# Output projection of a decoder layer: order of weight loads, a third product bank, sample products in a row, 22 early gate/up products, and a shorter reciprocal root

## The chip, the cores and the metric

The kernel runs on the 8 NeuronCores of one Trainium2 chip, each core with its own part of the batch and the same program; no core waits for another. The time of a run is that of the slowest core, in microseconds (us) on the device. TensorE is called PE here, VectorE DVE, ScalarE ACT, GpSimd POOL; SyncE issues the DMA transfers of this kernel.

## What is computed

One layer of a decoder trunk for a prompt of 2048 tokens and 128 sample tokens on each core (16 sequences of 8), model width 1024. The part that matters:

```python
merged = sigmoid(z_ga) * (y_pool @ w_a) + sigmoid(z_gb) * (y_hgrn @ w_b)
x = layer_norm(ALPHA * x + g1 * (merged @ w_out), ln1_g, ln1_b)   # first norm
h = x * (1 + sc2) + sh2
ffn = (silu(h @ w_gate) * (h @ w_up)) @ w_down
x = layer_norm(ALPHA * x + g2 * ffn, ln2_g, ln2_b)                # second norm
```

`g1`, `sc2`, `sh2`, `g2` are one vector for the prompt and one for each of the 16 sample sequences. D_FF is 2816, that is 22 blocks of 128.

## The kernel before

Activations are held transposed, 128 channels on the partitions, 8 blocks deep, tokens along the free dimension. The tokens form five tiles (`TILES`): four of 512 prompt tokens (tiles 0 to 3) and the sample tile 4 of 128. Weights arrive as float32 in two staging buffers (SyncE, `load_to`, L1390), are cast to bfloat16 by ACT (`cast_to`, L737) or by POOL, and live in six slots (`WBF`), used in turn: a slot is free when the products that read the block in it are done (`freed`). The kernel is written as one hand-ordered program for each engine, tied together by semaphores; a queue works strictly in its order.

The stage with the output projection is written in steps. In step `o` below 40 PE makes output product `o`, that is block `j = o % 8` of tile `o // 8`: 8 matmuls (`mm8`, L437) into PSUM bank `o % 2`, once product `o - 2` has been evicted (semaphore `xo`). DVE evicts it (`evict`): it multiplies by `g1` and adds to the residual tile `XR`, in one instruction of 512 columns on a prompt tile and in two of 128 columns on the sample tile. The residual tile is loaded by `load_xr`; three buffers serve five tiles, and tiles 3 and 4 are loaded after the spills of tiles 0 and 1. Both the `a` and the `b` products of the stage before ("halves", 80 in number, `mg`) are added by POOL into `MRG` (`mrg`, 40 in all), and the first output product waits for all 40.

The first norm works on tile `ti` in later steps (`ln_steps`, `LAGS[0]` = 3, 6, 4, 7):

- ACT, step 8·ti + k: for block k a bfloat16 copy and a square (L885, L886), together "squares k" below
- PE, step 8·ti + k + 3: their column sums, matmuls of one column (L660) into bank 4; at k = 0 PE first waits at L656 for the variance of the tile before (`lnv`), as bank 4 is used by all
- DVE, step 8·ti + 11: the small operations, on 4 columns (1 on the sample tile): mean, variance (`lnv`), reciprocal root, and a split into three bfloat16 parts (`lnc`, the last at L1251)
- PE, step 8·ti + 13: the broadcast of mean and root to all partitions (L669), banks 6 and 7
- DVE, steps 8·ti + 14 to 17: four pieces, each subtracts the mean and multiplies by the root on two blocks (two instructions of 128x1024)
- ACT, one step later each: the scale and shift into `HT` (L893), the input of the gate and up products; POOL then applies the norm's own scale (L1375), and SyncE spills the tile (`spill`, after `xa`). On the sample tile DVE makes its part of `HT` at once after the fourth piece.

A gate/up product `f` is a block `u` of 22 and a tile `ti` (`FO[f]`): 16 matmuls into the two banks of set `FSET[f]` (banks 2s and 2s + 1); ACT takes the gate half through Silu (`gate`, L900), DVE multiplies by the up half (`gate_mul`). There are 110. The first `NEARLY` of them are made within the steps, on two bank sets only; the others use four. After them comes the down projection (22 matmuls of L715 a product, 40 products in four banks) with the second norm, by the same `ln_part` code and with `LAGS[1]` = 1, 3, 2, 4; its last tile is the sample tile.

The order of SyncE's loads around the stage: the four blocks of `w_out` (`wo`), a wait for the last `a` half, residual tile 0, gate/up blocks 0 and 1, a wait for the last half, residual tiles 1 and 2, blocks 2 and 3, then the spills with further loads between them.

## Time and profile before

| | |
|---|---|
| time, median of 3 runs (lowest, highest) | 1376.54 us (1375.53, 1379.08) |
| profiled execution: its own time | 1374.47 us |
| profiled execution: span of its slowest core | 1372.9 us (all cores: 1359.9 to 1372.9) |
| mean granted TensorE clock of the cores | 0.948 to 0.954 |
| busy in the span: PE, DVE, ACT, POOL | 1193.0, 730.4, 550.1, 232.7 us |
| stage of the output projection | 706 to 875 us of the span |
| gate/up products after it, down projection | 875 to 1143 us, 1144 to 1373 us |

The profiled execution is that of one core, the slowest. Its own time holds the span and what lies around it. "Busy" is the time in which an engine had an instruction in work; a matmul at the lower clock is busy for longer, so a busy share alone does not tell how much was done. The granted clock is 1.00 at 2.4 GHz and 0.50 at 1.2 GHz; a window between has both. L numbers are lines of the kernel before.

### The profile page before, as it was taken

How to read it: one execution, taken by the hardware profiler on the slowest of the kernel's cores; microseconds unless marked ns; L12 is line 12 of the kernel's file. 1: busy time of each engine (PE TensorE's matmuls, PEld its weight loads, DVE VectorE, ACT ScalarE, POOL GpSimd, SP SyncE). 2: the span in 40 equal slices, each digit the busy share in tenths (PEclk: the TensorE clock that was granted, in tenths of full speed). 3: DMA queues.
4: the chain of work that ended last, by engine and by line, in shares of the span. 5: the costliest groups of instructions: out<-in, count | busy, mean ns of one | idle time of the engine just before them, and what ended most of it. 6: DMA issues, size and time to landing. Idle time of an engine off the chain costs nothing.

```text
span 1372.9 us, 27151 instructions; the slowest of 8 cores (1359.9 to 1372.9 us)
## 1 busy us (share of the span) xinstructions
PE 1193.0 (87%) x8920; PEld 643.1 (47%) x8920; DVE 730.4 (53%) x1507; ACT 550.1 (40%) x906; POOL 232.7 (17%) x192
## 2 busy tenths in 40 slices
PE   1457999999999998888988869999999998899984
PEld 0124556565565555443434444544444443444443
DVE  0465888888887886686536665321221221143355
ACT  4224554554545544341146545232322323432333
POOL 0012433333333333005421211100000000000000
PEclk9878999999999998898999979999999999999995
DMA  8952456474564644526884335141221115603212
GB/s 278 313 187 80 128 172 204 136 219 136 164 202 138 212 148 159 157 80 211 280 296 149 123 124 170 52 148 62 69 85 62 64 43 168 236 13 123 78 62 77
DMA packets 80134, 199.34 MB, mean 145 GB/s; under 512 B 5120, under 2 KB 29824, under 8 KB 69248
## 3 DMA queue, kind: packets, MB, share of 16 engines
q1 hardware_dynamic: 80000, 197.61, 44.2%
q8 instruction: 77, 1.26, 0.4%
q14 instruction: 57, 0.47, 0.1%
HBM read 152.21 MB, written 45.38 MB: 144 GB/s over the span
## 4 chain that ended last, share of the span: by engine, by line
PE 73%; DVE 8%; issue 7%; DMA 6%; ACT 4%; DVEq 0%; POOL 0%; SPq 0%; ACTq 0%; POOLq 0%
PE PS L437 54%; PE PS L715 10%; DVE arena L932 4%; PE PS L623 3%; DMA arena<-wd 2%; DVE arena L933 2%; DMA arena<-wada 2%; DVE arena L938 1%; DMA arena<-xT 1%; PE PS L669 1%; PE PS L534 1%; DMA arena<-win 1%; ACT arena L737 1%; PE PS L660 1%; PE PS L483 1%
## 5 line engine op out<-in xcount | busy, mean ns | idle before, releaser
L437 PE MATMUL PS<-arena 128*128 128x512 bf16 (+1 forms) x4320 | 855.8, 356 | 60.2 <-DVE arena L938 24.3
L437 PEld LDWEIGHTS PS<-arena 128*128 128x128 bf16 x4320 | 387.2, 100 | 465.9 <-issue 101.4
L932 DVE TENSOR_TENSOR arena<-arena,PS 128x512 bf16<-128x512 f32 (+3 forms) x230 | 174.2, 763 | 248.8 <-PE PS L437 220.6
L933 DVE SCALAR_TENSOR_TENSOR arena<-PS,arena 128x512 f32<-128x512 f32 (+2 forms) x146 | 97.8, 684 | 177.0 <-PE PS L715 102.5
L933 DVE SCALAR_TENSOR_TENSOR arena<-arena,PS 128x128 f32<-128x128 f32 (+1 forms) x336 | 135.6, 408 | 90.7 <-PE PS L483 38.6
L715 PE MATMUL PS<-arena 128*128 128x512 bf16 (+1 forms) x880 | 176.6, 361 | 1.3 <-DVE arena L932 0.7
L900 ACT ACTIVATE arena<-PS 128x512 f32<-128x512 f32 (+1 forms) x110 | 58.3, 532 | 209.3 <-PE PS L437 208.5
L737 ACT ACTIVATE arena<-arena 128x2048 bf16<-128x2048 f32 (+2 forms) x64 | 100.2, 1572 | 102.8 <-DMA arena<-wma 47.3
L715 PEld LDWEIGHTS PS<-arena 128*128 128x128 bf16 x880 | 81.0, 103 | 81.7 <-issue 7.9
L885 ACT ACTIVATE arena<-arena 128x512 bf16<-128x512 f32 (+1 forms) x80 | 44.8, 560 | 146.6 <-DVE arena L933 124.8
L1334 POOL TENSOR_TENSOR arena<-arena 128x512 bf16<-128x512 bf16 (+1 forms) x40 | 42.7, 1067 | 343.6 <-DVE arena L933 343.6
L932 DVE TENSOR_TENSOR arena<-arena 128x17 f32<-128x17 f32 (+11 forms) x236 | 83.4, 354 | 19.0 <-POOL arena L1375 1.2
L933 DVE SCALAR_TENSOR_TENSOR arena<-arena 128x512 bf16<-128x512 f32 (+4 forms) x154 | 75.9, 514 | 23.7 <-ACT arena L808 16.7
L1350 POOL CAST arena<-arena 128x2048 bf16<-128x2048 f32 (+1 forms) x48 | 79.5, 1656 | 5.1 <-POOL arena L1350 2.9
L989 DVE TENSOR_TENSOR_SCAN arena<-arena 128x512 f32<-128x512 f32 (+1 forms) x40 | 63.0, 1576 | 12.5 <-ACT arena L786 12.4
L623 PE MATMUL PS<-arena 128*128 128x128 bf16 x1088 | 67.5, 219 | 0.0
L793 ACT ACTIVATE arena<-PS 128x512 f32<-128x512 f32 (+1 forms) x80 | 42.4, 531 | 59.9 <-PE PS L437 59.9
L623 PEld LDWEIGHTS PS<-arena 128*128 128x128 bf16 x1088 | 61.7, 98 | 0.5
L660 PE MATMUL PS<-arena 128*128 128x1 bf16 x544 | 26.8, 164 | 32.6 <-ACT arena L885 29.3
L932 DVE TENSOR_TENSOR arena<-PS,arena 128x512 bf16<-128x512 f32 (+3 forms) x80 | 33.2, 415 | 36.7 <-PE PS L447 26.6
L1375 POOL TENSOR_SCALAR arena<-arena 128x512 f32<-128x512 f32 (+1 forms) x40 | 27.8, 704 | 139.7 <-ACT arena L893 118.2
L660 PEld LDWEIGHTS PS<-arena 128*128 128x128 bf16 x544 | 25.1, 98 | 50.5 <-issue 39.3
(71 smaller groups left out, 800.1 us busy)
## 6 DMA issues: line engine op xcount, KB each, us to landing
arena<-wada SPq DMA_DIRECT2D x24, 1024.0 KB, 8.5
arena<-wgu SPq DMA_DIRECT2D x22, 1024.0 KB, 5.7
arena<-win SPq DMA_DIRECT2D x18, 1024.0 KB, 7.8
arena<-gates SPq DMA_DIRECT2D x16, 1088.0 KB, 10.3
arena<-xT SPq DMA_DIRECT2D x8, 2048.0 KB, 15.2
gates<-arena SPq DMA_DIRECT2D x64, 256.0 KB, 6.1
arena<-wd SPq DMA_DIRECT2D x16, 704.0 KB, 4.8
arena<-wmb SPq DMA_DIRECT2D x16, 512.0 KB, 4.8
```

What stands on the lines that cost most here:

```text
L437: i = e.matmul(out, lhsT=wv[:, k, col:col + 128], rhs=act[:, k, c0:c0 + n], start=k == 0, stop=k == kc - 1)
L623: m = e.matmul(bk[:, ti * 128:(ti + 1) * 128], lhsT=UT[:, k, c0 + ti * 128:c0 + (ti + 1) * 128], rhs=vo[:, k, 0:128], start=k == 0, stop=k ...
L660: i = e.matmul(PS[4][:, 4 * z_ + tt:4 * z_ + tt + 1], lhsT=ring_[2 * (m % 4) + z_][:, tt * 128:(tt + 1) * 128], rhs=ONESB[:, 0:1], start=k ...
L715: i = e.matmul(PS[d % 4][:, :n], lhsT=wv[:, kc % 11, :], rhs=AT[kc][ti], start=kc == 0, stop=kc == 21)
L737: e.activation(out=wslot(w)[:, :nel], in_=STG[stg_slot[w]][:, :nel], func=AF.Copy).then_inc(s["cast"], 1)
L885: e.activation(out=ring_[2 * (m % 4)][:, :n], in_=X[:, k, :n], func=AF.Copy).then_inc(s["rbq"], 1)
L900: e.activation(out=TF[f % 2][:, :n], in_=PS[2 * FSET[f]][:, :n], func=AF.Silu).then_inc(s["fs"], 1)
L932: TT = lambda out, in0, in1, op: e.tensor_tensor(out=out, in0=in0, in1=in1, op=op)
L933: STT = lambda out, in0, sc, in1, op0, op1: e.scalar_tensor_tensor(out=out, in0=in0, scalar=sc, in1=in1, op0=op0, op1=op1)
L989: e.tensor_tensor_scan(out=P[:, :n], data0=E[:, :n], data1=F[:, :n], initial=1.0, op0=ALU.max, op1=ALU.mult).then_inc(s["pp"], 1)
L1334: e.tensor_tensor(out=c3(Q2[i % 2][:, :n]), in0=c3(QD[i % 3][:, :n]), in1=RP[i % 2][:, 0:nch].unsqueeze(2).to_broadcast([128, nch, n // nc ...
L1350: e.tensor_copy(out=wslot(w)[:, :nel], in_=STG[stg_slot[w]][:, :nel]).then_inc(s["cast"], 1)
```

## The change

- The output products use three banks, 0, 1 and 5, in turn (`OBANK`); product `o` waits for the eviction of `o - 3` (`OWAIT`).
- Each product waits for its own block of `w_out` and no longer for the fourth; residual tile 0 is issued by SyncE after the second block instead of the fourth, and the slots of the four blocks come free after products 33, 35, 37 and 39 (counted from 0) instead of all after 39.
- The eight products of the sample tile are all made in step 32, four to a bank (0 and 5), and DVE evicts them in two chunks of four (`evict_sample`), in steps 32 and 33.
- 22 gate/up products instead of 16 are made within the steps: number 3 moves from step 30 to 32, and one follows in each step up to 50. Their order (`FO`) covers blocks 0 to 5; ACT's casts of gate/up blocks 2 to 5 stand in steps 31, 33, 36 and 39, those of blocks 6 to 9 one after each of numbers 27 to 30, and the load of block 4 is moved ahead of the spill of tile 2.
- The reciprocal root in the small operations of both norms: the add of epsilon also halves, the start value comes from one operation instead of shift and subtraction, and two Newton iterations are made instead of three (the first with other constants).

```diff
@@ -14,6 +14,8 @@
 LN_EPS = 1e-5
 EPS2 = LN_EPS / (ALPHA * ALPHA)
 RMS_EPS = 1e-6
+RSQ0 = 0x5EDFFFF9
+RSQ = ((-1.407904506, 1.681914079), (-1.0, 1.5), (-1.0, 1.5))[:2]
 NCORE = 8
 NT = 2176
 NWB = 6
@@ -365,18 +367,28 @@
         assert yn == 20
         NZD = 4
         for u in range(4):
-            freed[UI[("wo", u)]] = ("out", 40)
-
-
-        FO = [(u, ti) for ti in range(2) for u in range(2)] + [(0, 2), (1, 2)]
-        FO += [(u, ti) for u in (2, 3) for ti in range(3)] + [(u, 3) for u in range(4)] + [(u, 4) for u in range(4)]
+            freed[UI[("wo", u)]] = ("out", 34 + 2 * u)
+
+
+        OBANK = [(0, 1, 5)[o % 3] for o in range(32)] + [0] * 4 + [5] * 4
+        OWAIT = [o - 2 if o >= 3 else 0 for o in range(32)] + [31] * 8
+        ocol = lambda o: (0 if o < 32 else 128 * (o % 4))
+        OSTEP = {o: [o] for o in range(32)}
+        OSTEP[32] = list(range(32, 40))
+        XSTEP = {o: [o] for o in range(32)}
+        XSTEP.update({32: [32], 33: [36]})
+        FO = [(0, 0), (1, 0), (0, 1), (1, 1), (2, 0), (2, 1), (0, 2), (1, 2), (2, 2), (3, 0), (3, 1), (3, 2), (4, 0), (4, 1), (4, 2)]
+        FO += [(u, 3) for u in range(5)] + [(5, 0), (5, 1)]
         FSTEP = {}
-        for f, o in enumerate((19, 22, 27, 30, 40, 40, 41, 42, 43, 44, 45, 46, 47, 48, 49, 50)):
+        for f, o in enumerate((19, 22, 27) + tuple(range(32, 51))):
             FSTEP.setdefault(o, []).append(f)
-        NEARLY = 16
+        NEARLY = len(FO)
         FSET = [1] * 4 + [f % 2 for f in range(4, NEARLY)]
-        FO += [(u, ti) for u in range(4, 22) for ti in range(5)]
+        FO += [(u, 4) for u in range(5)] + [(5, ti) for ti in range(2, 5)] + [(u, ti) for u in range(6, 22) for ti in range(5)]
         FSET += [f % 4 for f in range(NEARLY, 110)]
+        assert sorted(FO) == [(u, ti) for u in range(22) for ti in range(5)]
+        GCAST = {(5, 2): 6, (5, 3): 7, (5, 4): 8, (6, 0): 9}
+        GCAST.update({(u, 2): u + 4 for u in range(6, 18)})
         FPREV, before = [], {}
         for f in range(110):
             FPREV.append(before.get(FSET[f]))
@@ -675,7 +687,7 @@
                 unit_ready(UI[("gu", u)])
                 if FPREV[f] is not None:
                     e.wait_ge(s["at"], FPREV[f] + 1)
-                if u < 4:
+                if u < 6:
                     e.wait_ge(s["ht"], 8 * ti + 8)
                 wv = wslot(UI[("gu", u)])
                 b0 = 2 * FSET[f]
@@ -684,19 +696,19 @@
 
             e.wait_ge(s["mrg"], 40)
             steps = ln_steps(0, "pair")
-            for o in range(51):
-                if o < 40:
+            for st in range(51):
+                for o in OSTEP.get(st, []):
                     ti, j = o // 8, o % 8
                     c0, n = TILES[ti]
-                    unit_ready(UI[("wo", 3)])
-                    if o >= 2:
-                        e.wait_ge(s["xo"], o - 1)
-                    mm8(PS[o % 2][:, :n], v3(wslot(UI[("wo", j // 2)]), 8), (j % 2) * 128, MRG, c0, n, s["out"])
-                for part in steps.get(o, []):
+                    unit_ready(UI[("wo", j // 2)])
+                    if OWAIT[o]:
+                        e.wait_ge(s["xo"], OWAIT[o])
+                    mm8(PS[OBANK[o]][:, ocol(o):ocol(o) + n], v3(wslot(UI[("wo", j // 2)]), 8), (j % 2) * 128, MRG, c0, n, s["out"])
+                for part in steps.get(st, []):
                     ln_part(0, part)
-                if o == 40:
-                    e.wait_ge(s["xo"], 40)
-                for f in FSTEP.get(o, []):
+                for f in FSTEP.get(st, []):
+                    if f == 4:
+                        e.wait_ge(s["xo"], 36)
                     gate_up(f)
             e.wait_ge(s["lnx"], 20)
             for f in range(NEARLY, 110):
@@ -907,17 +919,16 @@
                     ln_part(0, part)
                 if o in (2, 4):
                     cast_to(UI[("gu", o // 2 - 1)])
-                if o == 39:
-                    cast_to(UI[("gu", 3)])
-                if o in (41, 43):
-                    cast_to(UI[("gu", o // 2 - 16)])
                 for f in FSTEP.get(o, []):
                     gate(f)
+                if o in (31, 33, 36, 39):
+                    cast_to(UI[("gu", 2 + (31, 33, 36, 39).index(o))])
             for f in range(NEARLY, 110):
                 gate(f)
-                if FO[f][1] == 2:
-                    u = FO[f][0]
-                    cast_to(UI[("gu", u + 4)] if u < 18 else UI[("wd", u - 18)])
+                if FO[f] in GCAST:
+                    cast_to(UI[("gu", GCAST[FO[f]])])
+                elif FO[f][1] == 2 and FO[f][0] >= 18:
+                    cast_to(UI[("wd", FO[f][0] - 18)])
             e.wait_ge(s["at"], 110)
             steps = ln_steps(1, "act")
             for d in range(max(steps) + 1):
@@ -1223,19 +1234,16 @@
                     seq_wait()
                     STT(var, PS[4][:, 4:4 + nt], 1.0 / 1024, msq, ALU.mult, ALU.subtract).then_inc(s["lnv"], 1)
                     e.wait_ge(s["lnv"], c + 1)
-                    seq(TS(var, var, EPS2, None, ALU.add))
+                    seq(TS(hx, var, EPS2, 0.5, ALU.add, ALU.mult))
                     seq_wait()
-                    seq(TS(rstd.bitcast(I32), var.bitcast(I32), 1, None, ALU.arith_shift_right))
-                    seq_wait()
-                    seq(TS(rstd.bitcast(I32), rstd.bitcast(I32), -1, 0x5f3759df, ALU.mult, ALU.add))
-                    seq(TS(hx, var, -0.5, None, ALU.mult))
-                    for _ in range(3):
+                    seq(TS(rstd.bitcast(I32), hx.bitcast(I32), -0.5, RSQ0, ALU.mult, ALU.add))
+                    for a_, b_ in RSQ:
                         seq_wait()
                         seq(TT(msq, rstd, rstd, ALU.mult))
                         seq_wait()
-                        seq(TT(msq, msq, hx, ALU.mult))
+                        seq(STT(msq, msq, a_, hx, ALU.mult, ALU.mult))
                         seq_wait()
-                        seq(STT(rstd, msq, 1.5, rstd, ALU.add, ALU.mult))
+                        seq(STT(rstd, msq, b_, rstd, ALU.add, ALU.mult))
                     seq_wait()
                     V, L = LNC[:, 0:8], LNC[:, 32:40]
                     if c:
@@ -1265,9 +1273,22 @@
                     seq_wait()
                     TT(x8(HT[:, :, 2048:2176]), x8(T8), mrow8(24), ALU.add).then_inc(s["ht"], 8)
 
+            def evict_sample(o):
+                j = o - 32
+                e.wait_ge(s["out"], o + 4)
+                if j == 0:
+                    e.wait_ge(s["xr1"], 32)
+                T4 = v3(TS1[:, 128 * j:128 * j + 512], 4)
+                m4 = MODT[:, 16 + j:20 + j, 1:17].unsqueeze(3).to_broadcast([128, 4, 16, 8])
+                seq(TT(x8(T4), x8(v3(PS[OBANK[o]][:, :], 4)), m4, ALU.mult))
+                seq_wait()
+                TT(XR[1][:, j:j + 4, :128], T4, XR[1][:, j:j + 4, :128], ALU.add).then_inc(s["xo"], 4)
+
             def evict(which, o):
                 ti, j = o // 8, o % 8
                 n = TILES[ti][1]
+                if which == 0 and ti == 4:
+                    return evict_sample(o)
                 sem, psem, pk = (s["xd"], s["dn"], 40) if which else (s["xo"], s["out"], 16)
                 X = XD[ti] if which else XR[ti % 3]
                 e.wait_ge(psem, o + 1)
@@ -1276,13 +1297,14 @@
                         e.wait_ge(s["xl%d" % ti], 16)
                     else:
                         e.wait_ge(s["xr%d" % (ti % 3)], 16 * (ti // 3 + 1))
+                bk = PS[o % 4 if which else OBANK[o]][:, :n]
                 if ti < 4:
-                    STT(X[:, j, :n], PS[o % (4 if which else 2)][:, :n], mcol(pk + j), X[:, j, :n], ALU.mult, ALU.add).then_inc(sem, 1)
+                    STT(X[:, j, :n], bk, mcol(pk + j), X[:, j, :n], ALU.mult, ALU.add).then_inc(sem, 1)
                 else:
-                    t_ = TS1[:, 128 * j:128 * j + 128] if which == 0 else LNTS[:, 0:128]
-                    if which and j:
+                    t_ = LNTS[:, 0:128]
+                    if j:
                         e.wait_ge(sem, o)
-                    seq(TT(s3(t_), s3(PS[o % (4 if which else 2)][:, 0:128]), mrow(pk + j), ALU.mult))
+                    seq(TT(s3(t_), s3(bk), mrow(pk + j), ALU.mult))
                     seq_wait()
                     TT(X[:, j, :n], t_, X[:, j, :n], ALU.add).then_inc(sem, 1)
 
@@ -1297,12 +1319,12 @@
                 TT(AT[u][ti], TF[f % 2][:, :n], PS[2 * FSET[f] + 1][:, :n], ALU.mult).then_inc(s["at"], 1)
 
             steps = ln_steps(0, "dve")
-            for o in range(51):
-                if o < 40:
+            for st in range(51):
+                for o in XSTEP.get(st, []):
                     evict(0, o)
-                for part in steps.get(o, []):
+                for part in steps.get(st, []):
                     ln_part(0, part)
-                for f in FSTEP.get(o, []):
+                for f in FSTEP.get(st, []):
                     gate_mul(f)
 
             for f in range(NEARLY, 110):
@@ -1476,7 +1498,7 @@
                 load_to(UI[("mb", j)])
                 load_row(2 * j - 2)
                 load_row(2 * j - 1)
-            load_to(UI[("wo", 3)])
+            load_to(UI[("wo", 1)])
 
             def load_xr(ti):
                 c0, n = TILES[ti]
@@ -1497,7 +1519,7 @@
             load_xr(2)
             load_to(UI[("gu", 3)])
             for ti in range(5):
-                if ti >= 3:
+                if ti >= 2:
                     load_to(UI[("gu", ti + 2)])
                 spill(ti)
                 if ti < 2:
```

## Rows read from the trace of the kernel before

**Rows 1.** The page, part 1: busy us, share of the span, instructions

```profile
PE 1193.0 (87%) x8920; PEld 643.1 (47%) x8920; DVE 730.4 (53%) x1507; ACT 550.1 (40%) x906; POOL 232.7 (17%) x192
```

**Rows 2.** Windows of core 2; after the length: busy us of each engine

```profile
806.00:830.60 24.60, 10.66 (x133) 9.83 (x130) 18.17 (x47) 9.63 (x24) 5.13 (x7) 0.65 0.25 87
830.60:854.00 23.40, 23.35 (x109) 10.50 (x110) 13.98 (x33) 15.99 (x20) 6.07 (x8) 0.93 0.60 180
960.00:1143.00 183.00, 183.00 (x1003) 89.21 (x1000) 37.76 (x62) 54.68 (x76) 0.00 (x0) 1.00 0.19 65
```

**Rows 3.** Timeline of PE: start us, us, operation, [idle before <-releaser]

```profile
705.96 6.16 PE L437 MATMUL PS<-arena 128*128 128x512 bf16 x16 [5.39 <-ACT arena L737]
...
758.10 0.36 PE L660 MATMUL PS<-arena 128*128 128x1 bf16 x8 [2.80 <-ACT arena L885]
758.45 7.03 PE L437 MATMUL PS<-arena 128*128 128x512 bf16 x24
...
800.70 5.34 PE L437 MATMUL PS<-arena 128*128 128x512 bf16 x24
...
817.83 0.29 PE L660 MATMUL PS<-arena 128*128 128x1 bf16 x2 [3.67 <-ACT arena L885]
...
822.82 2.72 PE L669 MATMUL PS<-arena 128*128 128x128 bf16 x24 [2.72 <-DVE arena L1251]
...
830.65 8.73 PE L437 MATMUL PS<-arena 128*128 128x512 bf16 x32 [3.23 <-ACT arena L893]
...
842.77 10.52 PE L437 MATMUL PS<-arena 128*128 128x512 bf16 x48
```

**Rows 4.** Timeline of DVE around and in the stage

```profile
695.06 0.69 DVE L933 SCALAR_TENSOR_TENSOR arena<-arena,PS 128x512 f32<-128x512 f32 x1 [1.06 <-PE PS L437]
...
743.84 2.54 DVE L932 TENSOR_TENSOR arena<-arena,PS 128x1024 f32<-128x1024 f32 x2
746.29 0.75 DVE L933 SCALAR_TENSOR_TENSOR arena<-PS,arena 128x512 f32<-128x512 f32 x1
...
757.68 0.16 DVE L933 SCALAR_TENSOR_TENSOR arena<-PS,arena 128x4 f32<-128x4 f32 x1
...
763.86 0.69 DVE L932 TENSOR_TENSOR arena<-arena,PS 128x512 bf16<-128x512 f32 x1 [1.06 <-PE PS L437]
```

**Rows 5.** Timeline of ACT in the same stage

```profile
703.91 1.91 ACT L737 ACTIVATE arena<-arena 128x2048 bf16<-128x2048 f32 x1 [1.46 <-DMA arena<-wo]
713.19 0.63 ACT L885 ACTIVATE arena<-arena 128x512 bf16<-128x512 f32 x1 [7.37 <-DVE arena L933]
...
749.58 1.52 ACT L893 ACTIVATE arena<-arena 128x512 bf16<-128x512 f32 x2 [0.56 <-DVE arena L932]
...
895.52 1.91 ACT L737 ACTIVATE arena<-arena 128x2048 bf16<-128x2048 f32 x1 [4.23 <-DMA arena<-wgu]
```

**Rows 6.** Timelines of GpSimd (its last addition) and of SyncE (residual tiles 1, 2)

```profile
701.07 1.68 POOL L1367 TENSOR_TENSOR arena<-arena 128x512 bf16<-128x512 f32 x2 [0.47 <-DVE arena L933]
...
706.31 8.44 SPq L1483 DMA_DIRECT2D arena<-xT  x2
```

**Rows 7.** The chain that ended last, around the residual load

```profile
697.35 14.89 DMA arena<-xT
```

**Rows 8.** DMA issues in two short windows: KB, us to landing

```profile
arena<-xT SPq DMA_DIRECT2D x1, 2048.0 KB, 19.2
...
arena<-xT SPq DMA_DIRECT2D x1, 2048.0 KB, 12.0
```

**Rows 9.** Timelines of PE and DVE at the end of the span

```profile
1338.03 2.72 PE L669 MATMUL PS<-arena 128*128 128x128 bf16 x24 [2.25 <-DVE arena L1251]
...
1363.45 0.80 PE L669 MATMUL PS<-arena 128*128 128x128 bf16 x6 [5.70 <-DVE arena L1251]
...
1359.49 0.42 DVE L932 TENSOR_TENSOR arena<-arena 128x1 f32<-128x1 f32 x2
...
1360.28 0.42 DVE L932 TENSOR_TENSOR arena<-arena 128x1 f32<-128x1 f32 x2
```


## The prediction

> **What bounds the kernel now.** First the page: TensorE (PE) is busy 87% of the span [rows 1], so a gain must be TensorE idle time or time at its lower clock. Second, windows of the stage that the diff touches (705 to 875 us) beside a later one [rows 2]. From 960 to 1143 us PE is busy all 183.0 us at granted clock 1.00: nothing to win. The one around the sample tile's output products (806 to 830.6) has PE busy only 10.66 of 24.60 us at clock 0.65; the next is full but at 0.93. Third, PE's own timeline with what ended each gap [rows 3]. It shows three kinds. (a) 5.39 us before the first product, on ScalarE's (ACT's) last weight cast. (b) A gap of 2.80 us before the column sums (L660) of tile 2, then 24 matmuls in 7.03 us where others take 5.2 to 5.3 (48 took 10.52): in part at the lower level, 1.2 of 2.4 GHz. It is put down to ACT, but PE waits at L656 for the variance, which VectorE (DVE) makes after the tile's last eviction (757.68 + 0.16; PE goes at 758.10) [rows 3, 4]. (c) On the sample tile each product of 128 columns waits for DVE, which is in the 2.54 us normalizing pieces of tile 2; the longest are 3.67, 2.72 and 3.23 us.
>
> **Part 1, weight order and first products.** Now every product waits for the cast of the fourth block, made from 703.91 to 705.82 [rows 5]. Afterwards product 0 needs the first block and the merged tensor, whose last addition on GpSimd ends at 702.75 [rows 6]: PE can start some 3 us earlier. Its eviction needs the residual tile, issued at 697.35 behind all four weight loads [rows 7]. Now it is issued after two, when the last `a` halves are done: DVE takes the first of the following halves at 695.06 [rows 4], a half lasts 1.73 us (half of a gate/up product, below), so about 693.3, 4 us earlier. It takes 12.0 to 14.9 us to land [rows 7, 8], by 708.2 at the latest against 712.25. In exchange blocks 3 and 4 land behind its 2 MB: block 4 at 709 to 711 instead of 703.9 (2 MB took 8.4 us, from that landing to 712.25). ACT casts it (1.91) before its first squares, which so start at 711 to 713 against 713.19 [rows 5], and gate block 0 is cast before squares 3. Residual tile 1, issued when the first two gate blocks are, keeps its time of 725.5 (706.31 + 19.2) [rows 6, 8] or gains the 2 us by which the DMA starts earlier. It is needed at product 8. While it is awaited PE fills three banks with products 8 to 10, and DVE empties them at 0.67 us each and not at PE's pace. From 724.5 that puts product 11's end at 727.1 against 732.3 now, and the variance of tile 0 at 728.7 instead of 733.7. PE alone would allow 5.8, a late landing or ACT's pairs of squares only 1 to 3. I take **4.0**, range 1 to 6.
>
> **Part 2, three banks on prompt tiles.** They let PE run one product further before it waits. But in the steps with pieces DVE works without a gap, an eviction 0.67 and a piece 2.46, 3.12 us a step against PE's 1.93 (1.73 and 0.2 for sums), up to the variance [rows 4], and PE must wait for that variance whatever the banks. The short gaps merge with the 2.80: one wait of 4 to 5 us. Gain **0**; a longer wait may bring the lower clock earlier or keep it longer: a loss of 0 to 1.7 on each of two tiles (1.7 is 7.03 less 5.3). I take **-0.9** together, since most of such a stretch would fall inside the idle time.
>
> **Part 3, sample products in a row, 22 early gate/up products.** What is lost now: 13.9 us idle in 806 to 830.6; in it 10.66 busy us do 6.3 us of work at full clock (eight products of a quarter's width, which is one gate/up product in all, 3.5; sums 1.4; a broadcast 1.4), 4.4 lost; and 7% of 23.4, 1.6, in the next window [rows 2]. Together **19.9**. Afterwards, on the clock of before: product 31 can start at 800.7, where now number 3 and it follow in 5.34 us [rows 3], and ends at 802.4; the eight run 802.7 to 806.2 (banks 0 and 5 need the eviction of 30, done at 801.5). Then comes one gate/up product in every step from 32 to 50, 3.46 us each (48 matmuls from 842.77 to 853.2, [rows 3]). Number 3 runs 806.4 to 809.8, number 4 from 810.0. It needs gate block 2: ACT's piece (1.5), squares (1.1) and cast (1.9) [rows 5] end it at 808.5, in time. DVE: piece to 807.1, chunk eviction, piece to 811.0, product, chunk, piece to 815.6. A chunk eviction is shown nowhere; each of its two instructions of 128x512 lies between the 0.69 of a 128x512 product from PSUM and 1.27, half of two instructions of 128x1024 in 2.54 [rows 4]; per element both say about 0.65 to 0.69, so 1.4 a chunk; at 2.54 a chunk the pieces come 2.3 later. Number 5 ends at 817.2; its product on DVE follows at 818.3, delayed by ACT's piece and squares, then the small operations of tile 3; the variance comes at 819.8. PE waits 2.9 us for it at step 35, since the sums of tile 4 stand ahead of number 6 (with the dearer chunk, 5.2), and then loses 1.7 at the lower clock. From there DVE needs 0.69 + 2.46 = 3.15 and ACT 1.5 + 0.4 + 0.6 = 2.5 a step, both under 3.46, with a cast (1.9) in four steps only, and two bank sets give a step of slack. Broadcasts find the root ready. So 4.6 are lost in place of 19.9: **15.3** gained, 13 at the dear chunk, 18.2 without the stall. The six extra products are moved, not added; they and the others are the cover, and without them the 2.72 and 3.23 us waits of (c) would be back. Casts of the later gate blocks now come within 12 us rather than 30 and find their loads, queued behind the last spill, on the way: some 5 us of waiting on ACT. A like wait of 4.23 us is in the trace [rows 5] and cost PE nothing, which was busy throughout, as four bank sets are in use there.
>
> The page "TensorE: Matmul & The Clock Gate" of the Trainium skill (section "Loop structure matters more than you think") says that a VectorE copy out of PSUM between groups leaves the matmuls warm. By that rule the wait at step 35 would not slow the clock and the gain would be 1.7 higher; the trace disagrees, as the waits of 2.80 and 3.23 us, both on compute engines and not on a DMA, were followed by matmuls in part at 1.2 GHz [rows 3].
>
> **Part 4, the root.** The shift, the add of its own, and one iteration of three operations go. An iteration is 0.79 us (1359.49 to 1360.28) [rows 9], the two small ones 0.32 net of the one that now waits: 1.1 a tile. In the first norm PE has other products meanwhile (part 3), and for tiles 0 to 2 the broadcast did not wait: 0. In the second norm the root is bare twice at the end: PE waits 2.25 us at 1338.03 for tile 3 and 5.70 at 1363.45 for tile 4 [rows 9], and between them DVE's pieces follow each other to the last sums. The gain is **2.2**; bounds 1.1 (the first given back to the clock: a slow broadcast takes 2.72 [rows 3] against 1.5) and 3.3.
>
> **Sum.** 4.0 - 0.9 + 15.3 + 2.2 = 20.6. The profiled execution took 1374.47 us (span 1372.9 and 1.6 around it), so 1353.9; the median shown, 1376.54, is 2.07 above it: **1356** as a median.
>
> **Rivals.** (R1) The start gives nothing: blocks 3 and 4 behind 2 MB hold ACT's squares until the old time. For it: three loads end within 2 us of need. Gain 16.6 or, with a dearer chunk or a second slow stretch, 15: 1360 to 1361.5. (R2) The clock keeps up at step 35 and the start gives all 6: gain 24 to 25, 1352. For it: gate/up products surround that wait. (R3) ACT is late at the casts: a cast, a piece, a pair of squares and a gate in one step are 4.4 us against 3.46; if each of the four such steps stalls PE by 1 us and costs a little of the clock too, 7 to 9 are lost: 1364. Against: the slack of one step. (R4) The wait moves to the end of the norm: PE stands before the sample tile's gate/up products until HT is there. It would need DVE-bound steps throughout; 17 to 20 returned, 1373 to 1376: no change. Against: 3.15 under 3.46. (R5) Slower: with two bank sets each early product waits for ACT's gate and DVE's product of the one two before, and where that round trip sets the pace at all 19 steps it costs (pace - 3.46) x 19. It decides from a pace of 4.55 us, where the 20.6 are gone; at 5 us it costs 29.3, 8.7 more than the gain: 1385. ACT's 4.4 comes near that in four steps, not in 19.
>
> **Chances.** Forecast (gain 17 to 23.5) 0.62; R1 0.15; R2 0.12; R3 0.06; R4 0.02; R5 0.03. The range takes in R1 and R2 and stops short of R3: 1350.5 to 1362. About 0.3%, 4 us, is what a measurement of this kernel can tell from no change: faster 0.95, same 0.02, slower 0.03.
>
> **What would show it.** PE's first product about 3 us after the last half; residual tile 0 landing before 708; one gap of 4 to 5 us ahead of the sums of tiles 2 and 3, none of 1.05; eight short products in 3.5 us; one gap near 3 us at step 35 and no other over 1 us until number 21; the broadcast gaps at the end 1.1 shorter each. Wrong would be: gaps between early gate/up products, a gap before number 22, or first squares of ACT later than now.

## The result, and the profile after

| | before | changed |
|---|---|---|
| time, median of 5 runs | 1378.31 us | 1358.63 us |
| ratio, 95% interval | | 0.9851 [0.9832, 0.9871] |
| repeat on another chip: ratio | | 0.9853 [0.9833, 0.9874] |

Forecast: 1356 us from a median of 1376.54, a gain of 20.6. Measured: 19.7 between the medians, and 20.2 in the repeat (1.47% of its 1373.99). One of the five runs of the changed kernel took 1484.41 us, with the cores of one die at a granted clock of 0.84 and the others at 0.96; the ratios are of the runs without such a disturbance.

The profiled execution of the changed kernel shows 1361.47 us, with a span of 1359.9 us on core 5. Cores 4 to 7 had a granted clock of 0.92 to 0.94 already from 640 to 700 us, in the stage before the edit, where cores 0 to 3 had 0.98 to 1.00, and cores 4 and 5 reach the edited stage at 707 and 709 us. In the repeat cores 4 to 7 reach it at 695 to 697, so the delay is not the edit's. Therefore stages are compared below by their own length and as means over the eight cores. The marks are read off PE's timelines: E is the end of the last half (start of the first output product less the idle time before it); B0 to B4 are the starts of the first norm's mean-and-root broadcasts for tiles 0 to 4, so E to B0 is the start of the stage and B4 to the end is all that comes after the norm.

| mean of 8 cores, us | E to B0 | B0-B1 | B1-B2 | B2-B3 | B3-B4 | B4 to end | E to end |
|---|---|---|---|---|---|---|---|
| before | 38.88 | 27.78 | 29.37 | 25.58 | 30.60 | 517.14 | 669.35 |
| changed | 35.77 | 27.92 | 30.38 | 31.80 | 29.27 | 493.54 | 648.67 |
| changed, repeat | 35.48 | 27.99 | 30.52 | 31.92 | 29.27 | 493.04 | 648.22 |

The changed kernel makes 13 gate/up products between B2 and B4, where before made 7. Six products at 3.46 us, 20.8 us of work, have moved from the last column into the two ahead of it. With that set right the four parts of the sum are: start (E to B0) 3.1 (repeat 3.4); tiles 1 and 2 (B0 to B2), -1.2 (-1.4); B2 to B4 56.2 + 20.8 - 61.1 = 15.9 (15.8); the rest 23.6 - 20.8 = 2.8 (3.3). Together 20.7 and 21.1. A mean of E to B0 is uncertain by about 0.9, as the cores of one execution of the changed kernel spread from 32 to 39 us there.

TensorE's timeline of the changed kernel on core 2 from tile 1 on (us, duration, instruction, count, idle before and its releaser) answers to [rows 3]:

```profile
789.54 3.73 PE L449 MATMUL PS<-arena 128*128 128x128 bf16 x64
...
796.97 3.61 PE L449 MATMUL PS<-arena 128*128 128x512 bf16 x16
...
806.91 0.29 PE L672 MATMUL PS<-arena 128*128 128x1 bf16 x2 [2.68 <-DVE arena L944]
807.38 6.55 PE L449 MATMUL PS<-arena 128*128 128x512 bf16 x16 [0.17 <-issue]
813.82 3.61 PE L449 MATMUL PS<-arena 128*128 128x512 bf16 x16
817.27 1.50 PE L681 MATMUL PS<-arena 128*128 128x128 bf16 x24
...
836.18 10.52 PE L449 MATMUL PS<-arena 128*128 128x512 bf16 x47
```

Its windows of the same stretch answer to [rows 2]: in the first, PE is now busy 31.73 of 34.80 us at clock 0.90 and in the second 23.54 of 23.70 at 1.00, where it was 10.66 of 24.60 at 0.65 and 23.35 of 23.40 at 0.93.

```profile
791.50:826.30 34.80, 31.73 (x202) 15.85 (x203) 19.35 (x36) 19.17 (x35) 6.50 (x8) 0.90 0.35 122
826.30:850.00 23.70, 23.54 (x118) 11.03 (x120) 13.97 (x29) 11.56 (x18) 6.07 (x8) 1.00 0.38 134
```

The eight short products run in 3.73 us without a gap. One wait is left, 2.68 us at step 35, for DVE's variance. The 16 matmuls after it take 6.55 us on this core instead of 3.61. In the 16 core profiles of the two executions they take 4.9 to 5.1 us eleven times, 6.5 four times and 3.61 once.

Waits on tiles 1 to 3, and the end, on core 5:

```profile
711.47 7.07 PE L449 MATMUL PS<-arena 128*128 128x512 bf16 x32 [2.34 <-POOL arena L1389]
...
721.71 0.25 PE L672 MATMUL PS<-arena 128*128 128x1 bf16 x4 [3.17 <-ACT arena L897]
...
764.53 0.37 PE L672 MATMUL PS<-arena 128*128 128x1 bf16 x8 [5.41 <-ACT arena L897]
764.97 7.02 PE L449 MATMUL PS<-arena 128*128 128x512 bf16 x24
...
1325.88 2.72 PE L681 MATMUL PS<-arena 128*128 128x128 bf16 x24 [0.93 <-DVE arena L1259]
...
1350.39 0.80 PE L681 MATMUL PS<-arena 128*128 128x128 bf16 x6 [4.59 <-DVE arena L1259]
```

The first product no longer waits for ACT's cast [rows 3, 5.39 us] but for GpSimd's merge, 2.34 us. Before, PE on core 2 stood three times on the way to tile 2's sums, twice 1.05 us and then the 2.80 of [rows 3]:

```profile
750.29 1.89 PE L437 MATMUL PS<-arena 128*128 128x512 bf16 x8 [1.05 <-DVE arena L933]
...
753.41 1.89 PE L437 MATMUL PS<-arena 128*128 128x512 bf16 x8 [1.05 <-DVE arena L933]
```

These 4.9 us are now one wait of 5.41, with 24 slow matmuls after it as before (7.0 to 7.6 us in the 16 core profiles, 7.03 before). At the end PE has nothing to do while DVE makes the last two roots (bare roots, below), and both waits are shorter: 2.25 to 0.93 and 5.70 to 4.59 [rows 9].

ACT and SyncE on core 5 show the other side of the new order of loads [rows 5, 6]. In ACT's timeline the third and fourth blocks are cast at 716.68 and 719.13, after a wait of 13 us for their load, and the first squares follow at once; SyncE issues the residual tile ahead of both blocks:

```profile
716.68 1.91 ACT L749 ACTIVATE arena<-arena 128x2048 bf16<-128x2048 f32 x1 [13.00 <-DMA arena<-wo]
719.13 1.91 ACT L749 ACTIVATE arena<-arena 128x2048 bf16<-128x2048 f32 x1 [0.55 <-DMA arena<-wo]
720.95 0.61 ACT L897 ACTIVATE arena<-arena 128x512 bf16<-128x512 f32 x1
```

```profile
700.76 0.59 SPq L1505 DMA_DIRECT2D arena<-xT  x1
701.45 2.63 SPq L1412 DMA_DIRECT2D arena<-wo  x2
```

First squares begin 11.8 us after the last half (720.95 less 709.13); before they began 12.6 after it (713.19 less 700.57). They are what PE waits 3.17 us for here. In nine of the 16 core profiles this wait is 1.3 to 4.4 us, in the other seven under 1.2.

### The profile page after: what moved, and what is told of

Its sections match the earlier page's. It is cut to its first block, busy times and chain, and to the rows that moved or that the text cites. A ratio compares the mean times of both kernels' runs of the same rounds, so it can differ in the third digit from the quotient of the medians.

```text
span 1359.9 us, 27046 instructions; the slowest of 8 cores (1339.8 to 1359.9 us)
## 1 busy us (share of the span) xinstructions
PE 1195.7 (88%) x8920; PEld 641.8 (47%) x8920; DVE 720.5 (53%) x1445; ACT 550.2 (40%) x906; POOL 233.0 (17%) x192
## 4 chain that ended last, share of the span: by engine, by line
PE 75%; DVE 7%; issue 7%; DMA 5%; ACT 4%; POOL 1%; DVEq 0%; SPq 0%; ACTq 0%; POOLq 0%
PE PS L449 56%; PE PS L727 9%; PE PS L635 3%; DVE arena L943 3%; DMA arena<-wd 2%; DVE arena L944 2%; DMA arena<-wada 2%; DVE arena L949 1%; DMA arena<-win 1%; PE PS L546 1%; PE PS L681 1%; ACT arena L749 1%; PE PS L672 1%; PE PS L495 1%; ACT arena L773 1%
## 5 line engine op out<-in xcount | busy, mean ns | idle before, releaser
L897 ACT ACTIVATE arena<-arena 128x512 bf16<-128x512 f32 (+1 forms) x80 | 44.8, 560 | 122.5 <-DVE arena L944 110.0
L943 DVE TENSOR_TENSOR arena<-arena 128x17 f32<-128x17 f32 (+14 forms) x190 | 75.9, 400 | 14.3 <-POOL arena L1397 1.2
L943 DVE TENSOR_TENSOR arena<-PS,arena 128x512 bf16<-128x512 f32 (+4 forms) x74 | 32.3, 436 | 32.4 <-PE PS L459 24.9
```

The lines of the kernel that those rows point to most:

```text
L897: e.activation(out=ring_[2 * (m % 4)][:, :n], in_=X[:, k, :n], func=AF.Copy).then_inc(s["rbq"], 1)
L943: TT = lambda out, in0, in1, op: e.tensor_tensor(out=out, in0=in0, in1=in1, op=op)
```

## The experiments

Each ratio is to the kernel before, timed on the same chip. Edits are to the changed kernel, except the first. The table has the same means of 8 cores as above, each from one profiled execution.

| us | ratio, 95% interval | E to B0 | B0-B1 | B1-B2 | B2-B3 | B3-B4 | B4 to end | E to end |
|---|---|---|---|---|---|---|---|---|
| 1 root alone, on before | 0.9979 [0.9966, 0.9992] | 37.28 | 27.63 | 29.16 | 24.63 | 30.32 | 513.93 | 662.95 |
| 2 load order and block wait undone | 0.9862 [0.9846, 0.9879] | 36.99 | 27.62 | 30.13 | 31.70 | 29.27 | 492.11 | 647.82 |
| 3 load order alone undone | 0.9875 [0.9858, 0.9892] | 38.58 | 27.90 | 30.49 | 32.31 | 29.27 | 492.02 | 650.57 |
| 4 two banks | 0.9860 [0.9834, 0.9887] | 37.38 | 27.65 | 29.58 | 31.31 | 29.26 | 492.42 | 647.61 |
| 5 16 early products | 0.9898 [0.9878, 0.9918] | 34.97 | 27.81 | 30.33 | 31.92 | 29.26 | 498.59 | 652.87 |
| 6 single evictions | 0.9883 [0.9843, 0.9923] | 34.50 | 27.83 | 30.37 | 34.36 | 29.26 | 491.26 | 647.58 |
| 7 one a step | 0.9879 [0.9856, 0.9902] | 34.77 | 27.94 | 30.45 | 34.54 | 30.16 | 491.99 | 649.85 |
| 8 variance early | 0.9752 [0.9735, 0.9768] | 35.42 | 23.73 | 27.75 | 27.43 | 29.27 | 493.22 | 636.83 |
| 9 the same, product 1 later | 0.9751 [0.9729, 0.9773] | 34.96 | 23.73 | 26.92 | 27.43 | 29.27 | 492.27 | 634.59 |
| 10 the same as 8, two banks from tile 1 | 0.9769 [0.9753, 0.9786] | 35.04 | 24.71 | 27.04 | 27.44 | 29.27 | 492.77 | 636.26 |

How far such a mean can be trusted differs by column. The changed kernel, its repeat and experiments 5 to 7 have the same start, and their means of E to B0 run from 34.5 to 35.8, 35.1 over all 40 core profiles. The kernel before and experiment 1 have the same start too, and their means are 38.9 and 37.3, together 38.1. So the start as a whole is worth 3.0 us (uncertain by 0.7), and a single E to B0 says little below 1.5. The means of the four columns from B0 to B4 are uncertain by up to 0.4, that of B4 to the end by 0.5 to 1.

**1. Root alone.** The hunks with `RSQ0`, `RSQ` and the small operations on the kernel before.

> The kernel before with nothing but the shorter reciprocal root. My account: in the first norm nothing, as for tiles 0 to 2 the broadcast does not wait, except on tile 3, where PE stands 2.72 us before the broadcast (now 1.1 less); in the second norm 1.1 us on tile 3 and 1.1 on the sample tile. In all 2 to 3.5 us off, ratio 0.9975 to 0.9985, and the last broadcast waits 4.6 us instead of 5.7. Rival (the root is hidden everywhere but at the very end): 1.1 us, ratio 0.999. Rival (each of ten roots counts): 11 us, ratio 0.992.

Gained: 0.21%, 2.9 us (1.1 to 4.7 by the interval). From the tile 0 broadcast of the second norm to the end the mean is 158.2 us after 161.35. Tile 3's interval lost 1.5 (37.06 to 35.54) and tile 4's 1.5 (25.48 to 24.01). That is more than the 1.1 a root that was expected, but not because the root is dearer. On tile 4 DVE's first small operation and the first part of the split stand 4.07 us apart before (core 2) and 2.97 here (core 0). The rest of tile 3's 1.5 is a pause of 0.37 between two of the last small operations that is gone here, and the rest of tile 4's is TensorE's clock: after the shorter wait for tile 3's broadcast the 22 matmuls of the next product take 1.39 to 1.54 us on six of eight cores, where before they took 2.1 to 2.5 on all. The last wait is 4.97 and not the 4.6 expected, as here the pause of 0.37 falls into the last root. PE before (core 2), then in the changed kernel (core 3):

```profile
1340.64 2.32 PE L715 MATMUL PS<-arena 128*128 128x128 bf16 x22
```

```profile
1310.04 2.72 PE L681 MATMUL PS<-arena 128*128 128x128 bf16 x24 [0.94 <-DVE arena L1259]
...
1312.65 1.45 PE L727 MATMUL PS<-arena 128*128 128x128 bf16 x22
```

In the first norm B2 to B3 is shorter by 0.95 as well, but that is the broadcast behind 2.72 us of waiting which part 3 hides in the full change. E to B0 is 1.6 shorter here, of which the root explains nothing: PE does not wait for the root of tile 0.

**2 and 3. The start.**

```diff
-                    unit_ready(UI[("wo", j // 2)])     (experiment 2 only)
+                    unit_ready(UI[("wo", 3)])
...
-            load_to(UI[("wo", 1)])                     (experiments 2 and 3)
+            load_to(UI[("wo", 3)])
```

> The changed kernel with the load order and the wait for the fourth block put back (three banks kept). My account: the start is worth 2 to 4 us, so this kernel takes 2 to 4 us more than the changed one: ratio to the kernel before 0.987 to 0.988; from the last half to the first sums of tile 1 some 33 us on every core, as before. Rival (R1, the start gives nothing): same ratio as the changed kernel, 0.985. Rival (the third bank alone gives the start, since PE has three products ready when the residual tile lands): ratio 0.985 to 0.986, and 31 us from the last half to the sums.

> The changed kernel with the residual tile loaded after all four blocks again, while each product keeps its own wait. If the earlier load of the residual tile makes the gain, this is as slow as with both put back (33 us from the last half to the first sums of tile 1, ratio 0.987 to 0.988). If the early start of PE and the early casts of blocks 3 and 4 make it, it is as fast as the changed kernel or faster, 29 to 31 us from the last half to those sums, since ACT then has its casts behind it when the residual lands at 12 us after the last half: ratio 0.984 to 0.985.

To B0 the stage takes 35.1 with both edits (40 core profiles), 37.0 with neither and 38.6 with the own-block wait alone. The last two are means of eight cores, uncertain by 0.5 and 1.2. PE in experiment 3, core 3, then DVE:

```profile
704.18 7.03 PE L449 MATMUL PS<-arena 128*128 128x512 bf16 x24 [2.41 <-POOL arena L1389]
716.36 3.25 PE L449 MATMUL PS<-arena 128*128 128x512 bf16 x8 [5.16 <-DVE arena L944]
```

```profile
715.47 2.07 DVE L944 SCALAR_TENSOR_TENSOR arena<-PS,arena 128x512 f32<-128x512 f32 x3 [13.15 <-DMA arena<-xT]
```

PE starts as early as in the changed kernel, fills its three banks, and then stands 5.16 us, since DVE has had no residual tile to evict with; the products on either side of the wait are partly at the lower clock. Six of the eight cores stand like this, for 4.6 to 7.7 us. On the other two, cores 4 and 6, the wait is under 1.1 us and E to B0 is 32.3 and 35.1. So an early start without an early residual tile gave nothing on six cores. The pair is worth 1.9 us by these means, just under the 2 to 4 expected; the timed ratios (0.9862 and 0.9853) cannot tell it from nothing.

**4. Two banks.** `OBANK` and `OWAIT` of tiles 0 to 3 as before.

```diff
-        OBANK = [(0, 1, 5)[o % 3] for o in range(32)] + [0] * 4 + [5] * 4
-        OWAIT = [o - 2 if o >= 3 else 0 for o in range(32)] + [31] * 8
+        OBANK = [o % 2 for o in range(32)] + [0] * 4 + [5] * 4
+        OWAIT = [o - 1 if o >= 2 else 0 for o in range(32)] + [31] * 8
```

> The changed kernel with two banks instead of three for the prompt tiles' products. My account: the third bank gives nothing in the steps with pieces; the gap of 5.4 us ahead of the sums of tile 2 splits into 1.05, 1.05 and 2.8 again, and the sums of tile 2 start as long after those of tile 1 as with three banks (within 0.5 us). At the start it may cost 0 to 2 us. Ratio to the kernel before 0.985 to 0.9865. Rival (a lead of one product on each tile is worth its 1.7 us): 5 us more, ratio 0.989.

With two banks tiles 1 and 2 are 1.3 us shorter (57.23 against 58.51). On all eight cores the gaps ahead of tile 2's sums are 1.05, 1.05 and 2.80 us again, and those ahead of tile 3's 1.05 and 2.80. Tile 2's sums start 23.5 us after tile 1's, as in the repeat, and tile 3's 29.9 after tile 2's where the repeat has 30.3. So the third bank brings PE no further in these steps, as expected; the 1.3 are mostly clock behind the waits. The start reads 2.3 longer than the 35.1 of three banks, but its cores run from 32.3 to 43.1 us, so this mean is uncertain by 1.5, and how much of the start's 3.0 is the third bank and how much the loads is not settled. The timed ratio does not tell the two forms apart.

**5. Sixteen early products.** The last six of the 22 stand after the norm.

```diff
+        FLATE = FO[16:]
+        FO = FO[:16]
+        FSTEP = {st: fs for st, fs in FSTEP.items() if fs[0] < 16}
         NEARLY = len(FO)
...
-        FO += [(u, 4) for u in range(5)]
+        FO += FLATE + [(u, 4) for u in range(5)]
```

> The changed kernel with 16 gate/up products within the steps instead of 22; numbers 16 to 21 come after the steps. My account: steps 45 to 50 (broadcast and pieces of the sample tile) have no cover, so PE waits there for DVE and ACT: 4 to 7 us idle and up to 1.7 at the lower clock, ratio to the kernel before 0.988 to 0.991. Rival (the six extra products only change places and the products in a row make the gain): ratio 0.985, no gap before number 16.

6.2 us slower than the changed kernel by the ratios (0.45% of 1374), and nearly all of it behind B4 (498.59 against 493.04). PE, core 0:

```profile
858.84 2.72 PE L452 MATMUL PS<-arena 128*128 128x512 bf16 x6 [4.38 <-DVE arena L946]
```

One wait of 4.38 us for the sample tile's `HT` (4.34 to 4.38 on all cores), and six matmuls in 2.72 us where they take 1.3: 5.8 together. The six extra products do no work that wasn't there; they stand in this wait.

**6 and 7. Evictions by one block; one sample product a step.**

```diff
-        XSTEP.update({32: [32], 33: [36]})
+        XSTEP.update({32: list(range(32, 36)), 33: list(range(36, 40))})      (experiment 6)
...
-        OSTEP = {o: [o] for o in range(32)}
-        OSTEP[32] = list(range(32, 40))
+        OSTEP = {o: [o] for o in range(40)}        (experiment 7, with XSTEP, banks and waits to match)
```

> The changed kernel with the sample tile's eight products evicted one at a time (two DVE instructions of 128 columns each), in the same two steps. DVE is busy 2 us longer over the two steps. My account: the only thing it can delay is the variance of tile 3, the gap at step 35 grows from about 2.5 us by up to 2, ratio 0.985 to 0.987. Rival (the chunk eviction matters as such, because gate products wait for DVE at every step): 5 us or more, ratio 0.989.

> The changed kernel with the sample tile's products one a step again (steps 32 to 39, one bank, evicted singly), each followed by a gate/up product as now; ACT's casts of blocks 2 to 4 move to steps 32, 35 and 37, as the slots come free later. My account: the waits of the kernel before were long because nothing stood between the products; with one gate/up product of 3.46 us in each step the round trip is covered, and this costs 2 to 6 us more than the changed kernel (late cast of block 2 before number 4, DVE 2 us longer): ratio 0.987 to 0.990. Rival (the row itself makes the gain): 13 us or more lost, ratio 0.995 or above.

In 6 the wait at step 35 is 5.0 us instead of 2.7, on all cores, and B2 to B3 is 2.4 longer: DVE's time in steps 32 and 33 goes straight into it. The timed interval is too wide to show it. PE, core 7:

```profile
809.75 0.29 PE L672 MATMUL PS<-arena 128*128 128x1 bf16 x2 [5.01 <-DVE arena L944]
```

In 7, with 22 early products kept, the sample products one in each step cost 3.5 us in B2 to B4 against the changed kernel. Before lost 15.8 there. So the cover of a full gate/up product in every step keeps at least four fifths of part 3 without the row and the chunks. The 3.5 are mostly a matter of three waits, here on core 3:

```profile
802.27 0.61 PE L447 MATMUL PS<-arena 128*128 128x128 bf16 x8 [2.01 <-DVE arena L942]
...
811.07 4.06 PE L447 MATMUL PS<-arena 128*128 128x512 bf16 x24 [2.23 <-ACT arena L747]
...
821.05 0.29 PE L670 MATMUL PS<-arena 128*128 128x1 bf16 x2 [1.81 <-ACT arena L896]
```

The first two are new: the sample products share one bank here, so product 32 waits for eviction 31 instead of 30, and gate block 2 is cast a step later. The third, at step 35, is 0.9 shorter than the changed kernel's. So the row itself may be worth less than 3.5. No run keeps the row and takes the cover away.

**8 to 10. The variance early.** Mean and variance are taken out of the small operations and made by DVE as soon as the sums can be there; the root stays.

```diff
+                if kind == "var":
+                    e.wait_ge(s["lns"], 8 * c + 8)
                 ... mean, mean squared, variance, as they were
                     STT(var, ...).then_inc(s["lnv"], 1)
+                    return
...
             for st in range(51):
+                for ti in (0, 3):
+                    if st == 8 * ti + 10:
+                        ln_part(0, ("var", ti, 0))
                 for o in XSTEP.get(st, []):
                     evict(0, o)
+                for ti, at_ in ((1, 17), (2, 25), (4, 43)):
+                    if st == at_:
+                        ln_part(0, ("var", ti, 0))
```

Early gate/up products 0 and 2 stand one step later, in steps 20 and 28; in experiment 9 product 1 stands in step 25; experiment 10 has two banks from product 8 on.

> The changed kernel with one thing moved: VectorE makes mean and variance of a tile as soon as its column sums can be there (tile 0 at the head of step 10, tile 3 at the head of step 34, tiles 1, 2 and 4 behind the evictions of steps 17, 25 and 43), not at the small operations of step 8 ti + 11; the root stays where it was. Early gate/up products 0 and 2 stand one step later (20 and 28). Theory V, TensorE's waits of 5.4, 4.2 and 2.7 us (and 1.7 ahead of tile 1's sums) are waits for this variance in VectorE's queue: they fall to under 1 us each, with the slow matmuls behind them, and the time falls by 7 to 11 us below the changed kernel, a ratio to before of 0.977 to 0.981. Rival D, VectorE is the bound of these steps (3.12 us a step against TensorE's 1.93 while pieces are on) and its whole queue sets the rate: the waits only change place, to the products that wait for a free bank; 0 to 3 us gained, ratio 0.983 to 0.986.

> As the kernel before this one, and early gate/up product 1 stands in step 25 instead of 22, within the steps in which VectorE has its pieces of tile 1. Theory D (VectorE sets the rate there): TensorE gets 3.46 us of work where it would wait for a bank, and the time falls by 1 to 3 us below the kernel with early variance. Theory V alone: no difference, within 1 us.

> The kernel with early variance (the first of these three), with three banks for the products of tile 0 only and two for those of tiles 1 to 3. The third bank cost some 1.1 us on tiles 1 and 2 where the wait for the variance was long. If it cost that only by merging the gaps ahead of that wait, then with the variance early the two forms differ by under 1 us; if three banks give TensorE slack over VectorE's pieces, this form is 1 to 3 us slower.

Experiment 8 has a ratio of 0.9752, some 14 us below the changed kernel. The gain was put at 7 to 11 and is over its top. By the profiles it is 11.4, all of it between B0 and B3 (90.4 to 78.9); the other 2.5 lie within the intervals of the two ratios. PE of experiment 8, core 7, at the sums of tiles 2 and 3, and of the changed kernel's repeat on the same core number:

```profile
748.01 0.36 PE L672 MATMUL PS<-arena 128*128 128x1 bf16 x8 [1.43 <-DVE arena L944]
748.37 1.89 PE L449 MATMUL PS<-arena 128*128 128x512 bf16 x8
...
752.08 5.34 PE L449 MATMUL PS<-arena 128*128 128x512 bf16 x24 [1.64 <-ACT arena L905]
...
777.38 0.36 PE L672 MATMUL PS<-arena 128*128 128x1 bf16 x8 [1.94 <-DVE arena L944]
777.74 1.89 PE L449 MATMUL PS<-arena 128*128 128x512 bf16 x8
...
806.64 0.29 PE L672 MATMUL PS<-arena 128*128 128x1 bf16 x2
```

```profile
780.12 0.37 PE L672 MATMUL PS<-arena 128*128 128x1 bf16 x8 [4.21 <-ACT arena L897]
780.58 7.67 PE L449 MATMUL PS<-arena 128*128 128x512 bf16 x24
...
812.78 0.29 PE L672 MATMUL PS<-arena 128*128 128x1 bf16 x2 [2.68 <-DVE arena L944]
813.24 4.98 PE L449 MATMUL PS<-arena 128*128 128x512 bf16 x16 [0.17 <-issue]
```

The wait at step 35 is gone on all eight cores, and so is the one of 1.72 us ahead of tile 1's sums. The other two are shorter, though not under the 1 us expected: 1.43 on every core, and 1.95 or less. The matmuls right after them are at full clock (8 in 1.89 us) but for one core of eight. Product 0, now a step later, waits another 1.64 us for its `HT` and then runs in step with the next product at full clock (24 in 5.34 us, where the 24 behind the old wait took 7.67). DVE's timeline shows what changed. In the changed kernel (first, core 2) the operations that end with the variance at 743.93 stand behind a piece (2.54 us) and two evictions (1.4), 3.9 us in all. In experiment 8 (second, core 7) they stand ahead of the piece and the evictions, and the wait is 4.0 shorter (5.41 to 1.43).

```profile
739.42 2.54 DVE L943 TENSOR_TENSOR arena<-arena,PS 128x1024 f32<-128x1024 f32 x2
741.88 1.40 DVE L944 SCALAR_TENSOR_TENSOR arena<-PS,arena 128x512 f32<-128x512 f32 x2
...
743.93 0.16 DVE L944 SCALAR_TENSOR_TENSOR arena<-PS,arena 128x4 f32<-128x4 f32 x1
```

```profile
746.41 0.74 DVE L944 SCALAR_TENSOR_TENSOR arena<-PS,arena 128x512 f32<-128x512 f32 x1
747.07 0.15 DVE L948 TENSOR_SCALAR arena<-PS 128x4 f32<-128x4 f32 x1
747.33 0.16 DVE L943 TENSOR_TENSOR arena<-arena 128x4 f32<-128x4 f32 x1
747.60 0.16 DVE L944 SCALAR_TENSOR_TENSOR arena<-PS,arena 128x4 f32<-128x4 f32 x1
747.77 2.55 DVE L943 TENSOR_TENSOR arena<-arena,PS 128x1024 f32<-128x1024 f32 x2
```

This settles what the releaser column left open: it names ACT's squares (L897) for the wait of 4.21 us, and the wait shrank when DVE's variance came earlier. The moved products 0 and 2 stand behind these waits in PE's order and cannot have shortened them; how much of the gain behind the waits is theirs was not run. B2 to B3, where no product moved, fell by 4.5 us (31.92 to 27.43).

Experiments 9 and 10 have intervals that overlap 8's. Product 1 later moves the ratio by 0.0001, but the intervals are wide enough for the 1 to 3 us of theory D, and the 0.8 less in B1 to B2 lies within the spread of the cores; this pair does not decide between the theories. Two banks lose 1.0 in B0 to B1 on every core (24.7 after 23.7) and read 0.7 less in B1 to B2, again within its spread: in the whole time the third bank neither costs nor gives anything that can be measured once the variance is early.

## Why the prediction was right, term by term

- **Start, +4.0; measured 3.1 and 3.4.** In its range of 1 to 6, and too high by 0.6 to 0.9, or by 1.0 against the 3.0 of all profiles. A limit that the prediction named is there: blocks 3 and 4 landed behind 2 MB and ACT's first squares came only 0.8 us earlier than before on core 5. The shares of the third bank and of the loads were not told apart beforehand, and experiments 2 to 4 do not settle them.
- **Third bank on tiles 1 and 2, -0.9; measured -1.2 and -1.4** (before to changed), 1.3 by experiment 4. The gaps merged as said; the first wait is 5.41, a little over the 4 to 5 forecast, the second 4.22. The bank brought PE no further there, and the loss is clock, as said: the 24 matmuls behind the second wait take 7.0 to 7.7 us on all cores now, where before cores 4, 6 and 7 had them at full clock, in 5.34.
- **Part 3, +15.3; measured 15.8 and 15.9.** What was lost afterwards was put at 4.6, of it 2.9 of waiting and 1.7 of clock. The wait is 2.68 us (1.85 to 2.05 on cores 4 to 7 of the first execution). The clock cost 1.4 us in eleven of 16 core profiles, 2.9 in four and nothing in one: 1.7 in the mean, as said. The cheap end of the chunk (1.4) was right: the first chunk's two instructions took 0.68 and 0.69 us, the second's 0.68 and 1.04. No gap over 1 us but this wait lies between early products (R3 and R5), and none ahead of number 22 (R4).
- **Root, +2.2; measured 2.8 and 3.3** by the remainder after B4, 3.1 and 2.9 in the second norm. The price of a root was right: the last wait fell by 1.11 (5.70 to 4.59), and tile 3's interval by 1.17. What the sum lacked is clock. Tile 4's interval fell by 1.6 in the mean. On six of 16 core profiles it is 24.5 after 25.5, the root alone; on the other ten it is 23.4 to 23.7, as the matmuls behind the shorter wait run at full clock (experiment 1).

For the wait at step 35 the forecast took the clock loss from the waits of 2.80 and 3.23 us [rows 3]. The runs agree: 15 of 16 core profiles show slow matmuls after that wait. The page "TensorE: Matmul & The Clock Gate" of the Trainium skill (section "Loop structure matters more than you think") has a VectorE copy out of PSUM leave the matmuls warm in a loop whose next matmuls follow immediately. Where they do here, the trace agrees: 48 took 10.52 us at full clock [rows 3] while DVE emptied the banks. At step 35 they do not follow immediately, PE stands 2.68 us, and the loss is 1.7. The prediction took the page's rule to cover such a wait as well and saw a disagreement in the waits of 2.80 and 3.23 us; it overlooked that condition.

The rivals R1 and R2 did not come: the start gave 3.1 to 3.4, neither 0 nor 6, and the clock did not keep up at step 35. That the forecast total is so close is partly luck, as the errors have opposite signs (against the mean of the two executions: start -0.75, banks -0.4, part 3 +0.55, root +0.85).

What the prediction named and did not price is that the changed kernel still waits four times for DVE's variance (1.72, 5.4, 4.2 and 2.7 us), with the lower clock behind most of them. On tiles 1 and 2 it stands in DVE's queue behind a piece and two evictions. That was in the rows [rows 3, 4]; experiment 8 took 14 us out of it by the ratios, 11.4 by the profiles.

Not settled: why the matmuls after the same wait of 2.68 us take 4.9 us on some cores and 6.55 on others.

## What to carry to other kernels

Price a wait with the clock behind it, and look at where in its producer's queue the awaited result is made: three small operations moved ahead of a long one were worth 14 us here, against 15.8 for the whole regrouping of products. An engine that is given more buffers can move its wait rather than lose it, as here on tiles 1 and 2. Compare a difference with the spread over the cores before splitting it further. When a load order lets an engine start sooner, find the other operand of its first consumer, here the residual tile.

## What the runs showed of the hardware

- The same wait does not cost the same clock on every core. After 2.68 us, 16 matmuls took 4.9 or 6.55 us and not 3.61. On the cores that ran the stage before at a granted clock below 1.00, waits of 1.98 to 2.05 us were followed by 5.0 to 5.1 us, one of 1.85 by 3.61. After the wait of 1.72 us ahead of tile 1's sums, the next 8 matmuls took the full-clock 1.89 in seven core profiles of the changed kernel and 2.3 to 3.4 in nine. In experiment 8 they took 1.89 after 1.43 us on every core, and after 1.94 or 1.95 us 1.89 on three cores and 3.47 on one. Before, after the second 2.80 us, 24 matmuls took 7.03 us on five cores and 5.34 on three.
- Dependent operations of 1 to 4 columns on VectorE start 0.26 to 0.27 us apart and are busy 0.15 to 0.17 (747.07, 747.33, 747.60 in experiment 8). Now and then one starts 0.37 later, as in experiment 1.
- A 2 MB residual load issued between weight loads of 1 MB took 12.4 us to land and the two blocks behind it some 15.2 (changed kernel, core 5), where before the same residual load behind the four blocks took 14.9 [rows 7].
